# Squares of seven RMS norms and of the layer norms: added by pairs in float32 on VectorE before TensorE sums them

**Profile.** The page is one execution under the profiler, slowest core; times in us unless marked ns, Lnnn a source line. Parts: engine busy times, 40 slices in busy tenths (PEclk is TensorE's granted clock), DMA queues, the critical chain, the costliest instruction groups (busy, mean ns, idle before and its releaser), DMA issues.

```text
span 712.0 us, 14321 instructions; the slowest of 8 cores (708.8 to 712.0 us)
## 1 busy us (share of the span) xinstructions
PE 673.0 (95%) x4080; PEld 322.1 (45%) x4080; DVE 434.8 (61%) x821; ACT 330.6 (46%) x582; POOL 49.7 (7%) x97
## 2 busy tenths in 40 slices
PE   0799999999999999999999999899999999999992
PEld 0334444444444444444445445455544455555540
DVE  1473139865677776487753246794567757855676
ACT  2533326553565323758623324454566533235573
POOL 0100001001010011100000001000101001010000
PEclk9999999999999999999999999999999999999997
DMA  8989699447072566965987899954604356371005
GB/s 217 165 161 185 102 172 159 79 62 111 12 112 42 83 89 159 160 156 77 237 141 181 163 227 163 175 77 83 110 12 89 60 113 129 90 120 31 2 30 240
DMA packets 32697, 85.05 MB, mean 119 GB/s; under 512 B 4832, under 2 KB 17632, under 8 KB 31200
## 3 DMA queue, kind: packets, MB, share of 16 engines
q0 software_dynamic: 13392, 45.85, 42.5%
q1 hardware_dynamic: 17216, 27.13, 14.9%
q10 hardware_dynamic: 2016, 11.15, 4.7%
HBM read 107.50 MB, written 11.86 MB: 168 GB/s over the span
## 4 chain that ended last, share of the span: by engine, by line
PE 82%; DMA 7%; DVE 4%; issue 3%; ACT 1%; SPq 1%; DVEq 1%; POOL 0%; ACTq 0%; POOLq 0%
PE bank L514 26%; PE bank L597 17%; PE bank L606 15%; PE bank L622 7%; PE bank L551 4%; PE bank L612 4%; PE bank L523 3%; DMA h<-xp 3%; PE bank L585 2%; PE bank L645 2%; DMA wring<-wts 2%; DMA Z<-glu 1%; SPq L1107 1%; DMA Z<-glu_s 1%; PE bank L632 1%
## 5 line engine op out<-in xcount | busy, mean ns | idle before, releaser
L514 PE MATMUL bank<-rows,wring 128*128 128x512 bf16 (+1 forms) x1256 | 238.5, 346 | 3.5 <-DVE glu L883 1.6
L514 PEld LDWEIGHTS bank<-rows,wring 128*128 128x128 bf16 x1256 | 111.4, 98 | 125.0 <-issue 9.8
L606 PE MATMUL bank<-rows,wring 128*128 128x512 bf16 (+1 forms) x640 | 130.5, 347 | 0.0
L597 PE MATMUL bank<-rows,wring 128*128 128x512 bf16 (+1 forms) x640 | 120.6, 347 | 0.1
L606 PEld LDWEIGHTS bank<-rows,wring 128*128 128x128 bf16 x640 | 58.3, 98 | 62.8
L1072 POOL DMA_DIRECT2D wring<-wts x82 | 43.5, 532 | 595.6 <-PE bank L514 216.1
L966 DVE TENSOR_TENSOR h<-bank,h 128x512 f32<-128x512 f32 (+1 forms) x80 | 47.7, 610 | 57.6 <-PE bank L597 57.1
L597 PEld LDWEIGHTS bank<-rows,wring 128*128 128x128 bf16 x640 | 56.6, 98 | 57.0 <-issue 0.7
L676 ACT ACTIVATE stat<-h 128x512 bf16<-128x512 f32 (+1 forms) x100 | 53.9, 549 | 40.6 <-DVE h L978 35.5
L758 ACT ACTIVATE rows<-h 128x512 bf16<-128x512 f32 (+1 forms) x80 | 43.4, 562 | 59.4 <-DVE h L966 58.5
L972 DVE SCALAR_TENSOR_TENSOR at<-at,bank 128x512 f32<-128x512 f32 (+1 forms) x80 | 48.4, 605 | 28.1 <-ACT at L763 28.1
(11 more groups left out here) (95 smaller groups left out, 583.4 us busy)
## 6 DMA issues: line engine op xcount, KB each, us to landing
wring<-wts POOLq DMA_DIRECT2D x82, 512.0 KB, 7.0
Z<-glu SPq DMA_DIRECT2D x64, 135.0 KB, 6.4
wide<-xp ACTq DMA_DIRECT2D x2, 2048.0 KB, 10.9
y_p<-h ACTq DMA_DIRECT2D x4, 1024.0 KB, 10.8
h<-xp SPq DMA_DIRECT2D x2, 2048.0 KB, 15.7
y_p<-h SPq DMA_DIRECT2D x3, 1024.0 KB, 4.0
Z<-glu_s SPq DMA_DIRECT2D x16, 151.5 KB, 5.4
h<-xp SPq DMA_DIRECT2D x4, 512.0 KB, 11.6
```

Source lines behind the costliest of these rows:

```text
L514: mm = pe.matmul(b[:, 0:T(t)], lhsT=wt(t, chunk, k), rhs=src[:, k, 0:T(t)], start=(k == 0), stop=(k == 7))
L597: mm = pe.matmul(b[:, 0:T(t)], lhsT=wt(t, chunk, k), rhs=yc(t)[:, k, 0:T(t)], start=(k == 0), stop=(k == 7))
L606: mm = pe.matmul(b[:, 0:T(t)], lhsT=wt(t, (f"gate{l}", oc), k), rhs=hb(t)[:, k, 0:T(t)], start=(k == 0), stop=(k == 7))
```

**Timings so far.**

- Time, median of 3 runs: 717.18 us
- Profiled execution, its own time: 713.57 us
- Span of its slowest core: 712.0 us (cores: 708.8 to 712.0)
- TensorE busy: 673.0 us, 95%
- VectorE busy: 434.8 us, 61%
- ScalarE busy: 330.6 us, 46%
- Mean granted TensorE clock, by core: 0.990 to 0.994

**Reference program.**

```python
def _rmsnorm(x, g):
    y = x * lax.rsqrt(jnp.mean(x * x, axis=-1, keepdims=True) + EPS)      # over 1024 features
    return y * g

def _layernorm(x, g, b):                                                 # over 512 features
    mu = jnp.mean(x, axis=-1, keepdims=True)
    var = jnp.mean(jnp.square(x - mu), axis=-1, keepdims=True)
    return (x - mu) * lax.rsqrt(var + EPS) * g + b

# layer 0 (even)
hn = _rmsnorm(h, norm_g[0]);  proj = hn @ w_in_even
y_a = a_bg * causal_conv3(a_cg * a_x) * silu(a_z)
y_b = silu(_layernorm(causal_conv31(b_val * sigmoid(b_gate)) + bias)) * silu(b_z)
h = h + concat(y_a, y_b) @ w_out_even
h = h + (p[0] @ ple_proj[0]) * sigmoid(h @ ple_gate[0])
# layer 1 (odd)
hn = _rmsnorm(h, norm_g[1]);  u, z = split(hn @ w_in_odd)
h = h + (pool(u) * silu(z)) @ w_out_odd
h = h + (p[1] @ ple_proj[1]) * sigmoid(h @ ple_gate[1])
y = _rmsnorm(h, final_norm_g)
```

**Change tried.** Seven RMS norms are in `PAIRS`, with the number of their chunk pairs (of four): (0,1), (2,1), (0,2), (1,2) and (2,2) with all four, (1,1) and (3,1) with three. In a pair ScalarE writes both squares as float32 into two places of twice the width, VectorE adds them into one bfloat16 chunk, and TensorE sums that chunk alone. The next pair is written to the same two places, so its first square waits for the addition. In the layer norms of all five tiles the copy of a chunk becomes an addition of two chunks (half as many instructions), the squares are written in float32 and added by pairs (`sqp`, new), and `lm` and `lq` have two matmuls each in place of four.

```diff
+PAIRS = {(0, 1): 4, (1, 1): 3, (2, 1): 4, (3, 1): 3, (0, 2): 4, (1, 2): 4, (2, 2): 4}
+
+def paired(t, n, k=0):
+    return k < 2 * PAIRS.get((t, n), 0)
 
 def summed(t, n):
-    return list(range(8))
+    return [k for k in range(8) if k % 2 or not paired(t, n, k)]
+
+def square_chunk(t, n, k):
+    if not paired(t, n):
+        return k
+    return 4 + k // 2 if paired(t, n, k) else (7, 0)[k % 2]
...
         p.put("ACT", e + 3 * f, "sqb", t, *rest)
-        p.put("DVE", e + 4 * f, "xbb", t, *rest)
+        if rest[0] % 2:
+            p.put("DVE", e + 4 * f, "xbb", t, *rest)
+            p.put("DVE", e + 7 * f, "sqp", t, *rest)
...
     p.put("ACT", when, "square", t, n, k)
-    if k in (3, 5) and not direct(t, n):
-        p.put("DVE", when + 4 * f, "add", t, n, k // 4)
+    if k % 2 and paired(t, n, k):
+        p.put("DVE", when + 4 * f, "add", t, n, k)
...
+    def whole(t, n, k):
+        return squared(t, n)[:, 2 * (k % 2):2 * (k % 2) + 2, 0:T(t)].rearrange("p k t -> p (k t)").bitcast(F32)
+
+    def wholeb(t, j):
+        return stat[su(t)][:, 2 + 2 * (j % 2):4 + 2 * (j % 2), 0:T(t)].rearrange("p k t -> p (k t)").bitcast(F32)
+
     def squares_there(t, n, k):
+        if paired(t, n, k):
+            return past("add", (t, n, k))
...
-                for j in range(4):
-                    pe.wait_ge(*past("xbb" if first == 0 else "sqb", (t, j)))
-                    mm = pe.matmul(moment(name, t), lhsT=c512[:], rhs=stat[su(t)][:, first + j, 0:T(t)], start=(j == 0), stop=(j == 3))
+                for j in (1, 3):
+                    pe.wait_ge(*past("xbb" if first == 0 else "sqp", (t, j)))
+                    mm = pe.matmul(moment(name, t), lhsT=c512[:], rhs=stat[su(t)][:, first + j // 2, 0:T(t)], start=(j == 1), stop=(j == 3))
...
-            pe.matmul(sbank(("ss", t, n))[:, 0:T(t)], lhsT=onesb[:], rhs=squared(t, n)[:, k, 0:T(t)],
-                      start=(k == 0), stop=(k == 7)).then_inc(*up("psum", (t, n, k)))
+            pe.wait_ge(*squares_there(t, n, k))
+            pe.matmul(sbank(("ss", t, n))[:, 0:T(t)], lhsT=onesb[:], rhs=squared(t, n)[:, square_chunk(t, n, k), 0:T(t)],
+                      start=first, stop=(k == 7)).then_inc(*up("psum", (t, n, k)))
...
-            act.activation(out=squared(t, n)[:, k, 0:T(t)], in_=x_in(t, n)[:, k, 0:T(t)], func=AF.Square).then_inc(*up("sq", (t, n, k)))
+            if paired(t, n) and k > 1:
+                act.wait_ge(*past("add", (t, n, (k - 2) | 1)))
+            act.activation(out=whole(t, n, k) if paired(t, n, k) else squared(t, n)[:, square_chunk(t, n, k), 0:T(t)], in_=x_in(t, n)[:, k, 0:T(t)], func=AF.Square).then_inc(*up("sq", (t, n, k)))
...
-            act.activation(out=stat[su(t)][:, 4 + j, 0:T(t)], in_=bank(("conv", t, j))[:, 0:T(t)], func=AF.Square, bias=pa[:, j, 3:4]).then_inc(*up("sqb", (t, j)))
+            if j > 1:
+                act.wait_ge(*past("sqp", (t, 1)))
+            act.activation(out=wholeb(t, j), in_=bank(("conv", t, j))[:, 0:T(t)], func=AF.Square, bias=pa[:, j, 3:4]).then_inc(*up("sqb", (t, j)))
...
+        def add(t, n, k):
+            dve.wait_ge(*past("sq", (t, n, k)))
+            dve.tensor_tensor(out=squared(t, n)[:, 4 + k // 2, 0:T(t)], in0=whole(t, n, 0), in1=whole(t, n, 1), op=ALU.add).then_inc(*up("add", (t, n, k)))
...
-            dve.tensor_copy(out=stat[su(t)][:, j, 0:T(t)], in_=xb(t, j)).then_inc(*up("xbb", (t, j)))
+            dve.tensor_tensor(out=stat[su(t)][:, j // 2, 0:T(t)], in0=xb(t, j - 1), in1=xb(t, j), op=ALU.add).then_inc(*up("xbb", (t, j)))
+
+        def sqp(t, j):
+            dve.wait_ge(*past("sqb", (t, j)))
+            dve.tensor_tensor(out=stat[su(t)][:, 6 + j // 2, 0:T(t)], in0=wholeb(t, 0), in1=wholeb(t, 1), op=ALU.add).then_inc(*up("sqp", (t, j)))
```

More of the change, by code:

```diff
@@ L109 @@
 SLOTS = {"sum": 1, "gate": 10, "map": 4}
-def direct(t, n):
-    return True
+PAIRS = {(0, 1): 4, (1, 1): 3, (2, 1): 4, (3, 1): 3, (0, 2): 4, (1, 2): 4, (2, 2): 4}
+def paired(t, n, k=0):
+    return k < 2 * PAIRS.get((t, n), 0)
 def summed(t, n):
-    return list(range(8))
+    return [k for k in range(8) if k % 2 or not paired(t, n, k)]
[3 more added lines that the diff above has]
+    return 4 + k // 2 if paired(t, n, k) else (7, 0)[k % 2]
 OPENING = {0: (("v", 0), ("g", 0)), 1: (("v", 0), ("g", 0), ("z", 0))}
@@ L567, in lnsum @@
         def lnsum(t):
-            for name, first, emptied in (("lm", 0, ("xc", (t, 3))), ("lq", 4, ("lnv", t))):
+            for name, first, emptied in (("lm", 0, ("xc", (t, 3))), ("lq", 6, ("lnv", t))):
                 if t < S:
@@ L572, in lnsum @@
                     take(("ln", S), emptied)
-                for j in range(4):
-                    pe.wait_ge(*past("xbb" if first == 0 else "sqb", (t, j)))
-                    mm = pe.matmul(moment(name, t), lhsT=c512[:], rhs=stat[su(t)][:, first + j, 0:T(t)], start=(j == 0), stop=(j == 3))
+                for j in (1, 3):
+                    pe.wait_ge(*past("xbb" if first == 0 else "sqp", (t, j)))
+                    mm = pe.matmul(moment(name, t), lhsT=c512[:], rhs=stat[su(t)][:, first + j // 2, 0:T(t)], start=(j == 1), stop=(j == 3))
                 mm.then_inc(*up("lnsum", (name, t)))
         def sum_(t, n, k):
-            if k == 0:
+            first = k == summed(t, n)[0]
+            if first:
                 take_sum(("ss", t, n), ("ln", (t, n)))
[L581 to L584, removed]
-            pe.matmul(sbank(("ss", t, n))[:, 0:T(t)], lhsT=onesb[:], rhs=squared(t, n)[:, k, 0:T(t)],
-                      start=(k == 0), stop=(k == 7)).then_inc(*up("psum", (t, n, k)))
+            pe.wait_ge(*squares_there(t, n, k))
+            pe.matmul(sbank(("ss", t, n))[:, 0:T(t)], lhsT=onesb[:], rhs=squared(t, n)[:, square_chunk(t, n, k), 0:T(t)],
+                      start=first, stop=(k == 7)).then_inc(*up("psum", (t, n, k)))
         def out(t, l, oc):
@@ L939, in xc @@
         def xc(t, j):
-            dve.wait_ge(*past("xbb", (t, j)))
+            dve.wait_ge(*past("xbb", (t, j | 1)))
             dve.wait_ge(*past("m2", t))
@@ L961, in hmid @@
                 if t not in (2, 3):
-                    dve.wait_ge(*squares_there(t, 0, oc))
+                    dve.wait_ge(*past("sqd" if t == 0 and oc % 2 else "sq", (t, 0, oc)))
             else:
@@ L1046, in yc_ @@
                                      op0=ALU.mult, op1=ALU.mult).then_inc(*up("yc", (t, m)))
-        stages = {"scale": scale, "dsquare": dsquare, "wc": wc, "add": add, "glu": glu_, "xbb": xbb, "cx": cx_, "a0": a0, "a1": a1, "a2": a2, "ya0": ya0, "ya": ya, "lnv": lnv,
+        stages = {"scale": scale, "dsquare": dsquare, "wc": wc, "add": add, "glu": glu_, "xbb": xbb, "sqp": sqp, "cx": cx_, "a0": a0, "a1": a1, "a2": a2, "ya0": ya0, "ya": ya, "lnv": lnv,
                   "xc": xc, "xn": xn, "yb": yb, "hmid": hmid, "gp": gp, "hend": hend, "window": window, "pd": pd, "yc": yc_}
```

**Forecast.** The prediction took TensorE, busy 673.0 of 712.0 us, to bound the kernel where the change acts: 717.2 - 9.3 (matmuls removed) + 2 (new waits) = 710 us, range 707.0 to 715.0.

**Outcome.** Change in run time: +1.0%.

The kernel after takes 722.87 us (median of 4 runs), the one before 716.93 us in the same comparison: ratio 1.0105, 95% interval [1.0085, 1.0125]. The change makes the kernel 1% slower, about 7.5 us, and 710 us with a range of 707 to 715 had been forecast.

A forecast was written before the change was run, and what follows sets the result against it.

The forecast's parts named there:

- TensorE bounds the kernel, so nearly every matmul taken away shortens the path: RMS and layer norm sums: 42 wide matmuls of 0.216 us and four narrow ones removed save 9.3 us.
- 26 additions of 0.69 us, 4.2 us net in the layer norm: On VectorE: 17.9 us of RMS additions plus 4.2 us in layer norms, beside TensorE if they fit its slack.
- At the sum of norm (0,1) they just fit: Sum of norm (0,1): the addition would end near 193.15, before the matmul needing it starts near 194.0.
- A backlog of 2.5 us in the second half of a gate stage, mostly hidden; 1.5 to 2 us of new waits in all: Second half-gate: VectorE 2.47 us per chunk against TensorE's 2.16, over eight chunks; six free banks and later work hide most.
- The forecast's own opposite case: Four gate stages: backlog stops TensorE 2.5 us in each, 10 us; ScalarE's waits add 1 to 2; about 720 us.

**Why the prediction was wrong.**

**The main cause.** The additions, with the waits that they bring, cost about 10.4 us, where 2 us had been forecast, and the matmuls saved gave back about 3.9 us, where 9.3 had been forecast. The 10.4 us are those of 26 such additions in the kernel before, with all the waits and no matmul saved; the 3.9 us are 2.0 with the RMS matmuls left out and nothing added, and 1.9 with the layer norm's part alone. The forecast took TensorE as the only pace of the kernel, with VectorE's work beside it. In the second half of a gate stage this does not hold. There ScalarE makes the root of the first tile's norm in a block of 3.9 us (two table loads of 1.28 us and two activations), holds up the tanh and the square of the second tile meanwhile, and from then on VectorE works almost without a gap until the last chunk: its gate steps, the first tile's scales and now the additions. Whatever is put into that stretch makes the last square of the second tile's norm later, and behind it its sum, its root, and the scaled rows that TensorE needs in the odd stage. The lines of the kernel before that show the stretch (start, length, then idle before), L679 the root's first table load, L840 a scale, L676 a square, the last of them that of the second tile's last chunk:

```profile
194.28 1.28 ACT L679 ACT_TABLE_LOAD   x1
...
199.50 0.69 DVE L972 SCALAR_TENSOR_TENSOR at<-at,bank 128x512 f32<-128x512 f32 x1 [1.60 <-ACT at L763]
...
200.10 0.75 DVE L840 SCALAR_TENSOR_TENSOR rows<-h,pars,rt 128x512 bf16<-128x512 f32 x1
200.76 0.68 DVE L978 SCALAR_TENSOR_TENSOR h<-at,h 128x512 f32<-128x512 f32 x1
...
201.37 1.41 DVE L840 SCALAR_TENSOR_TENSOR rows<-h,pars,rt 128x512 bf16<-128x512 f32 x2
...
202.69 0.68 DVE L972 SCALAR_TENSOR_TENSOR at<-at,bank 128x512 f32<-128x512 f32 x1
...
212.31 0.63 ACT L676 ACTIVATE stat<-h 128x512 bf16<-128x512 f32 x1 [0.35 <-DVE h L978]
```

And the last square of the same norm after the change, whose first table load starts at 194.33:

```profile
214.49 0.63 ACT L699 ACTIVATE stat<-h 128x512 bf16<-128x512 f32 x1 [0.35 <-DVE h L1004]
```

The time from the start of the root's first table load to the start of the last square of norm (1,1), in the first gate stage (one core of each kernel; its eight cores agree to 0.03 us):

| kernel | us |
|---|---|
| before | 18.03 |
| 26 matmuls fewer, no additions | 18.02 |
| before, with 26 additions that wait for nothing | 18.96 |
| the same, each waiting for its square | 20.00 |
| the same, and ScalarE waiting for the additions | 20.09 |
| after, with the first additions moved behind a scale | 20.05 |
| after | 20.16 |

The whole times go the same way: additions of the same size that wait for nothing cost 3.8 us, with a wait for their squares 9.1 us, with ScalarE's waits 10.4 us (8.7 to 12.0), all without any matmul saved. About half of the price, 5.3 us, is thus the place that the additions have to take; 3.8 us is what they cost without any wait, and ScalarE's waits add 1.3 us, which is inside the noise. An addition that needs nothing runs while ScalarE makes the root and VectorE would idle (one of the three of norm (1,1) did, from 196.04 us, while the root was made from 195.05 to 198.96 us); one that needs a square made behind the root can't. It either holds up the scales (idle time of 3.58 us in front of it) or, moved behind them, stands in the full stretch, and both took the same time: with the move the ratio was 1.0126, and 1.0105 without, with overlapping intervals.

The Trainium skill, page "ScalarE: Activation LUTs", section "What ACT_TABLE_LOAD costs", gives about 1283 ns for the load and a further drain of about 1380 ns, 2.66 us for a switch. The trace agrees on the load, 1.28 us, but shows no such drain here: the activation behind the second load starts at 198.26, 0.02 us after its end at 198.24. The measurement decides, and the block is 3.9 us long.

**"TensorE bounds the kernel, so nearly every matmul taken away shortens the path": the step that failed first.** 9.3 us were to be saved. With the layer norm's part alone the kernel was 1.9 us faster (3.7 us forecast; the interval is 0.5 to 3.4), and with the 26 RMS matmuls alone left out, and no addition, 2.0 us faster (5.6 forecast; interval 0.7 to 3.2). Together 3.9 us, less than half. By the times between stages the layer norm's part gave 2.9 us: 1.9 in pass 1, all that its eight matmuls there are worth, and 1.0 in pass 2. So this step failed above all for the RMS sums. In the kernel before TensorE did run back to back in these stages, but with little to spare. With the RMS matmuls left out it came to the odd stage of pass 1 1.4 us earlier, waited there for scaled rows, and the odd stage took 1.0 us more (48.9 us, 47.9 before). At the end it had waited 1.6 us for the last norm's last square already, and the four matmuls of norm (2,2) were worth nothing: the last stretch took 75.9 us with and without them. That TensorE has no idle time before a matmul shows that its data came in time, not how much earlier it was there.

**"26 additions of 0.69 us, 4.2 us net in the layer norm": right.** The additions took 0.688 us. The Trainium skill, page "VectorE: DVE Perf Modes", section "The perf-mode tier table", has float32 `tensor_tensor` at the 1x tier and a float32 copy at 2x; the trace agrees that the addition is the slower of the two, with 0.689 us where it replaced a copy of 0.425 us. In the layer norm the additions cost no time that shows: the even stage of pass 1 went from 121.4 to 119.5 us, and its 8 wide matmuls are 1.73 us.

**"At the sum of norm (0,1) they just fit": right.** Its four matmuls ran back to back, 1.03 us from 193.26.

**"A backlog of 2.5 us in the second half of a gate stage, mostly hidden; 1.5 to 2 us of new waits in all": the term that was mis-sized.** The backlog was seen and is real, but its sum was not right, and its way to TensorE was missed. The sum gave VectorE 2.47 us a chunk against TensorE's 2.16, with one scale a chunk and each step at its full length. In the lines before, steps back to back start 0.60 to 0.66 us apart, not 0.69 to 0.75, and from 199.50 to 202.69 one chunk takes VectorE 3.19 us, as three scales fall on it: VectorE was behind TensorE there before the change, so the additions met no slack. And the forecast looked at free banks, while the larger part went by the norm of the second tile. From the sum of norm (0,1) to the middle of the odd stage of pass 1 (190 to 262 us) TensorE waited after the change 0.8 us for a bank, 0.9 us for the last square of norm (1,1) and 0.9 us for its scaled rows, 2.6 us for one of four gate stages; before there was no wait in that window:

```profile
PE bank L653 <- DVE rows L865: 0.9, 1, 0.9
PE bank L606 <- ACT stat L699: 0.9, 1, 0.9
PE bank L633 <- DVE at L998: 0.8, 1, 0.8
```

The measured price is 10.4 us with all the waits, against 2 us forecast. The forecast's own opposite case, 10 us of stalls and 1 to 2 us of ScalarE's waits, was close in size to what these kernels measured, and its 720 us was left outside the range. In part that is luck: its mechanism was a backlog that stops TensorE in the gate stage, and in the window above only 0.8 of 2.6 us were such a wait, for a bank.

**The sum.** 10.4 - 2.0 - 1.9 is 6.5 us, where the change measured 7.5 us, interval 6.1 to 9.0. The parts were measured one by one, each to about 1.5 us, and the matmuls' part without the additions; with them it may be worth still less. The microsecond between the two sums lies inside the noise, and whether there is anything in it is not settled. Nor is it shown that no other order of VectorE's queue would do better: only one move was tried.

**What to carry to other kernels.**

A full TensorE is a sum of just-in-time arrivals. Before counting a removed matmul as gain, find the next place where TensorE needs something that VectorE and ScalarE make in a chain of their own, and look how early it was there. Work moved to an engine with a low average (VectorE 61% here) has to be priced in the stretch in which its inputs exist: between that moment and the end of the stage there may be no idle time, however much there is before it. Idle time in front of one instruction is not what it costs: with the first additions moved behind a scale, 11 us of it in front of the additions were gone, 5.0 us of waits of ScalarE for additions were new, and the time did not get shorter.

**What had not been expected of the hardware.**

The matmuls, additions and table loads took what rows of before had shown. Not expected was how far a root's block on ScalarE reaches: 3.9 us of it delay the next tanh, and VectorE then has no gap longer than 0.35 us for some 10 us, so that what is lost in that stretch is still lost at its end. Counted from the root's first table load, VectorE's first gate step behind the block starts 0.71 us later than before (5.93 and 5.22 us), two more additions of 0.60 us each stand behind it, and the last square comes 2.13 us later (20.16 and 18.03 us).
